# Loading x in the head of a hybrid decoder layer over two DMA queues

## The chip, the cores and the metric

The kernel runs on the 8 cores of one Trainium2 chip. Each core computes one of the eight prompt sequences and 16 of the 128 sample rows; the cores exchange nothing. The metric is the device time of the slowest core, in microseconds (us). A core has TensorE (matrix products), VectorE, ScalarE and GpSimd for elementwise work, SyncE for sending transfers, and 16 DMA engines that move the data of all its queues. In the profile PE is TensorE, PEld its weight loads, DVE VectorE, ACT ScalarE, POOL GpSimd and SP SyncE.

## The reference, cut to what matters

```
u = rmsnorm(x, g_norm)                       # x: 2048 x 1024 per core
z = u @ w_in                                 # 1024 x 5120
a_val, a_glu, a_gate, b_x, b_gate = split(z)
v  = a_val * sigmoid(a_glu)
v  = silu(layernorm(dwconv31(v))) * silu(a_gate)
xb = dwconv4(b_x)
yb = rglru(xb) * silu(b_gate)                # a gated linear recurrence
h  = x + concat(v, yb) @ w_out
y  = rmsnorm(h + (p @ w_pe) * sigmoid(h @ w_pg))
```

The change concerns only how x (stored as `xT_p`, features on the partitions) comes into memory for the first line.

## The kernel before, in words

The 2048 positions are cut into four tiles of 512 (`NT`, `TN`). Tile t of x is `xf[t]`, 128 partitions by 8 feature blocks by 512 positions in float32, 2 MB; it comes in two halves of four feature blocks, 1 MB each, each with a semaphore of its own (`d_x0[0]`, `d_x0[1]` for tile 0, `d_x[2 * t + half]` for the others). The weights `w_in` come as 40 pieces of 128 by 1024, sent by GpSimd (`cast(n)`, line 1200), whose transfers turn float32 into bfloat16 on the way, into a ring of eight buffers.

The order of the work is written out by hand for each engine, and each engine works through its list in order. What matters here is the head, before the unit loop that takes up most of the time:

- SyncE (lines 1387 to 1396) sends the constants `cst`, the two halves of tile 0, the sample rows `xs`, and `blk`. Then it waits until the first weight piece has landed (line 1393) and sends the six halves of tiles 1 to 3.
- GpSimd (from line 1277) waits for the first half of tile 0, sends four weight pieces with two small fills between them, sends `identb`, and then does `add_sq(1)` (three additions of squares), waits for `identb`, builds `diagB` from it (`diag_b(0)`), and does `add_sq(2)`, `cast(4)` and so on.
- ScalarE (from line 792) does three small functions for the decay, then `sq_x(0)`: eight squares, the first four after `d_x0[0]`, the others after `d_x0[1]` (line 673). Then come the sample's square, `root_x(0)` (logarithm and exponential for the inverse root), `sq_x(1)` and further tiles.
- VectorE adds part of the squares (`add_sq`, line 919) and, once `root_x(t)` is done, scales tile t to the bfloat16 `uT` (`uT_scale`, line 913).
- TensorE runs `xstat(0)` (line 394; a matmul with a matrix of ones sums the squares over the features; line 400 for the first four blocks of tile 0, line 403 for its two sums, lines 407, 409 and 410 for later tiles), `a_pair(0, 0)`, the sample's statistics, `xstat(1)`, `a_pair(1, 0)`, `a_pair(0, 1)`, `xstat(2)` and so on. `a_pair(c, nt)` (line 585) multiplies tile nt with two weight pieces, 16 matmuls on lines 593 and 595, and waits first for both pieces: the first two pieces sent for c = 0, the third and the fourth for c = 1.

The first matmuls of line 424 (`inproj`) are those of the first unit of the main stage, after all `a_pair` calls.

Of the kernel before, what the change touches and what calls it, by code (L numbers as in the profile page):

```python
# [20 lines left out]
NT = SEQ // TN  # L21
# [65 lines left out]
def build_nc():  # L87
    nc = bass.Bass("TRN2", target_bir_lowering=False)

    def din(name, shape):  # L90
        return nc.dram_tensor(name, shape, F32, kind="ExternalInput").ap()
# [4 lines left out]
    xT_p = din("xT_p", [128, 8 * SEQ])  # L96
# [33 lines left out]
    def at(name, off, shape, dt=F32):  # L130
        return nc.alloc_sbuf_tensor_at(name, shape, dt, offset=off)
# [62 lines left out]
    xf = [at(f"xf{t}", o_cv + 16 * KB1 * t, [128, 8, TN]) for t in range(NT)]  # L194
# [89 lines left out]
    def flat(t_):  # L284
        return t_[:].rearrange("p a b -> p (a b)")

    def xcols(kc, t, n=1):
        return slice((8 * t + kc) * TN, (8 * t + kc + n) * TN)

    def rows_of(c):  # L290
        return ret0[:] if c == 0 else cvb[:, 4 * c - 4:4 * c, 1, :]
# [17 lines left out]
    with ExitStack() as es:  # L309
# [3 lines left out]
        def sems(n, name):  # L313
            return [sem(f"{name}{i}") for i in range(n)]
# [3 lines left out]
        d_x0 = sems(2, "d_x0_")  # L318
        d_x = sems(8, "d_x")
# [28 lines left out]
        def piece_in(n):  # L348
            return d_cast[n % RING], 16 * (n // RING + 1)
# [317 lines left out]
        def _(act):  # L667
            def sq_x(t):
                if t >= 2:
                    act.wait_ge(e_xs, t - 1)  # L670
                for kc in range(8):
                    if kc % 4 == 0:
                        act.wait_ge(d_x0[kc // 4] if t == 0 else d_x[2 * t + kc // 4], 16)
                    act.activation(out=xsq[t % 2][kc][:], in_=xf[t][:, kc, :], func=AF.Square).then_inc(a_sqx, 1)
# [110 lines left out]
            def root_y(s):  # L785
# [3 lines left out]
                act.wait_ge(a_lny, s + 1 + (s == 3))  # L789
                act.activation(out=ps[:], in_=ps[:], func=AF.Exp, scale=-0.5).then_inc(a_rby, 1)  # L790

            act.wait_ge(d_cst, 16)
            act.activation(out=der[:, D_T0, :], in_=vecs_sb[:, V_LAM, :], func=AF.Abs).then_inc(a_dec, 1)
            act.wait_ge(a_dec, 1)
# [1 line left out]
            act.wait_ge(a_dec, 2)  # L796
            act.activation(out=der[:, D_T2, :], in_=der[:, D_T1, :], func=AF.Ln, bias=1.0).then_inc(a_dec, 1)
            sq_x(0)
            act.wait_ge(d_xs, 16)
            act.activation(out=xsqs[:], in_=xs[:], func=AF.Square).then_inc(a_smp, 1)  # L800
            root_x(0)
# [563 lines left out]
        @block.sync  # L1365
        def _(sp):
            def spread_v(c, g):
                sp.wait_ge(v_v, A_NO[(c, 3)] + 1)
                if c > 0:
                    sp.wait_ge(e_cv, 4 * (c - 1) + g + 1)  # L1370
                sp.dma_start(out=vI[:, g, 8:8 + TN], in_=vch[c % 2][32 * g:32 * g + 32, :, :]).then_inc(d_vI[g], 16)

            def return_v(c):
                for g in range(4):
                    sp.wait_ge(a_ln, 4 * c + g + 1)
                    sp.dma_start(out=rows_of(c)[32 * g:32 * g + 32, :, :], in_=cvb[:, 4 * c + g, 0, :]).then_inc(d_ret[c], 16)

            def load_hb(n):
                if n >= NHB:
                    sp.wait_ge(d_hb[n % NHB], 32)  # L1380
                sp.dma_start(out=hb[n % NHB][:], in_=xT_p[:, xcols(n % 8, n // 8)]).then_inc(d_hb[n % NHB], 16)

            def store_hb(n):
                sp.wait_ge(v_y, n + 1)
                sp.dma_start(out=yT_p[:, xcols(n % 8, n // 8)], in_=hb[n % NHB][:]).then_inc(d_hb[n % NHB], 16)

            sp.dma_start(out=cst_sb[:], in_=cst).then_inc(d_cst, 16)
            for k in range(2):
                sp.dma_start(out=xf[0][:, 4 * k:4 * k + 4, :],
                             in_=xT_p[:, xcols(4 * k, 0, 4)].rearrange("p (k s) -> p k s", k=4)).then_inc(d_x0[k], 16)  # L1390
            sp.dma_start(out=flat(xs), in_=xT_s).then_inc(d_xs, 16)
            sp.dma_start(out=blk32[:], in_=blk).then_inc(d_blk, 16)
            sp.wait_ge(*piece_in(0))
            for t in range(1, NT):
                for hf in range(2):
                    sp.dma_start(out=xf[t][:, 4 * hf:4 * hf + 4, :],
                                 in_=xT_p[:, xcols(4 * hf, t, 4)].rearrange("p (k s) -> p k s", k=4)).then_inc(d_x[2 * t + hf], 16)
            sp.wait_ge(p_zero, 2)
            for c in range(8):
                for g in range(4):  # L1400
                    spread_v(c, g)
            sp.wait_ge(e_cv, NU)
            sp.dma_start(out=flat(wdw_sb), in_=wdw).then_inc(d_wdw, 16)
            sp.wait_ge(v_stA2, 1)
            sp.dma_start(out=na_p, in_=flat(stA)).then_inc(d_out, 16)
            for c in range(8):
                return_v(c)
            sp.wait_ge(a_stB, 8)
            sp.dma_start(out=nb_p, in_=flat(stB)).then_inc(d_out, 16)
            sp.wait_ge(e_sz, max(DONE_NO[PIECES[n]] for n in range(len(PIECES)) if n % RING < 4) + 1)  # L1410
            sp.dma_start(out=sca_sb[:].rearrange("p a b c -> p (a b c)"), in_=scaT[:, 0:4 * NS * 30]).then_inc(d_sca, 16)
            sp.wait_ge(e_sz, 40)
            for n in range(4):
                load_hb(n)
            sp.wait_ge(v_mixB, NU)
            sp.dma_start(out=scb_sb[:].rearrange("p k c s -> p (k c s)"), in_=scbT).then_inc(d_sst, 16)
            sp.dma_start(out=flat(sh_sb), in_=shT).then_inc(d_sst, 16)
            for n in range(4, 8):
                load_hb(n)
            sp.wait_ge(v_smp, V_S["red3"])  # L1420
            sp.dma_start(out=sca_sb[:].rearrange("p a b c -> p (a b c)"), in_=scaT[:, 4 * NS * 30:]).then_inc(d_sca, 16)
            for n in range(8, 16):
                load_hb(n)
            sp.wait_ge(v_hst, 8)
            sp.dma_start(out=nh_p, in_=hst[:]).then_inc(d_out, 16)
            sp.wait_ge(v_smp, V_S["vs"])
            sp.dma_start(out=na_n, in_=flat(vs)).then_inc(d_out, 16)
            sp.dma_start(out=nb_n, in_=flat(bxs)).then_inc(d_out, 16)
            sp.wait_ge(v_smp, V_S["red7"])
            for n in range(16, NHB):  # L1430
                load_hb(n)
            for n in range(32):
                store_hb(n)
                if n % 2 == 1 and n >= 3 and n - 2 + NHB < 32:
                    load_hb(n - 3 + NHB)
                    load_hb(n - 2 + NHB)
                if n == 8:
                    sp.dma_start(out=na_s[:, :, :], in_=sca[:, 1:30, :], max_dma_last_dim=4096).then_inc(d_shift, 16)
                    sp.dma_start(out=nb_s[:, :, :], in_=scb[:, 1:3, :]).then_inc(d_shift, 16)
                if n == 16:  # L1440
                    sp.wait_ge(v_smp, V_S["h"])
                    sp.dma_start(out=nh_s, in_=flat(hs)).then_inc(d_out, 16)
            sp.wait_ge(v_smp, V_S["y2"])
            sp.dma_start(out=yT_s, in_=flat(xs)).then_inc(d_out, 16)
            sp.wait_ge(d_shift, 32)
            sp.wait_ge(d_out, 16 * 7)
            for k in range(NHB):
                sp.wait_ge(d_hb[k], 16 * (4 if k < 32 - NHB else 2))
# [74 lines left out]
```

## Time and profile before

| what | us |
|---|---|
| median of 3 runs | 672.96 |
| lowest, highest of these runs | 672.47, 674.95 |
| the profiled execution | 672.26 |
| span of its slowest core, core 0 (first to last instruction) | 670.7 |
| spans of the other cores | 663.7 to 670.4 |
| TensorE busy on core 0 | 612.7 (91% of the span) |
| VectorE, ScalarE, GpSimd busy | 430.4, 369.3, 173.7 |

The profile is of one execution, and rows are of core 0 unless they say otherwise. Times of a row count from the start of the core's span. "Busy" of TensorE includes matmuls that overlap, so it is no measure of its peak. The 16 DMA engines serve three kinds of queue: q0 is GpSimd's (software), q1 those of SyncE and ScalarE (hardware), and q8 and q14 load instructions.

### The profile page before, as it was taken

To read this page: it belongs to the slowest core of one execution; us is meant where nothing else is said; L and a number is where in the kernel's file an instruction comes from. 1 tells how busy PE (TensorE), PEld (TensorE's weight loads), DVE (VectorE), ACT (ScalarE), POOL (GpSimd) and SP (SyncE) were. 2 spreads that over 40 slices of the span, in tenths; PEclk is the share of its full clock that TensorE was granted. 3 is DMA by queue.
4 is the path that set the end of the run, shared out by engine and by line. 5 is a ranking of instruction groups with operands and counts; after the bars stand their busy time and mean duration, and the time that the engine had idled before them with its cause. 6 is when DMAs were issued, how large, how long until landed. Compare 5 with 4: busy or idle time off the path is not lost.

```text
span 670.7 us, 10935 instructions; the slowest of 8 cores (663.7 to 670.7 us)
## 1 busy us (share of the span) xinstructions
PE 612.7 (91%) x3186; PEld 278.0 (41%) x3186; DVE 430.4 (64%) x642; ACT 369.3 (55%) x593; POOL 173.7 (26%) x225
## 2 busy tenths in 40 slices
PE   3599899999999999999999668997999999999891
PEld 1243444444444444444444323443444444455340
DVE  0567257777777777776798965765347555636475
ACT  3485366667566675668687776781124343523252
POOL 1335112223223231131322556875400000000000
PEclk9889999999999999999999977998999999989997
DMA  8947522635425336251532754789921231570203
GB/s 174 299 128 111 106 52 51 103 57 83 75 50 96 53 57 111 50 96 26 99 71 48 123 113 100 123 146 274 267 68 17 90 130 18 118 224 1 98 32 129
DMA packets 41928, 68.17 MB, mean 102 GB/s; under 512 B 6960, under 2 KB 20656, under 8 KB 40832
## 3 DMA queue, kind: packets, MB, share of 16 engines
q0 software_dynamic: 19616, 28.88, 27.8%
q1 hardware_dynamic: 22256, 38.59, 19.1%
q8 instruction: 28, 0.46, 0.3%
q14 instruction: 28, 0.23, 0.1%
HBM read 79.15 MB, written 10.83 MB: 134 GB/s over the span
## 4 chain that ended last, share of the span: by engine, by line
PE 76%; DVE 9%; issue 5%; DMA 5%; ACT 4%; DVEq 0%; POOL 0%; SPq 0%; ACTq 0%; POOLq 0%
PE psg L424 27%; PE psg L458 8%; PE psg L521 7%; PE psg L510 7%; PE psg L508 6%; PE psg L485 6%; PE psg L448 4%; DMA xf<-xT_p 3%; PE psg L593 2%; PE psg L595 2%; PE psg L525 2%; DVE hb L1033 1%; DMA cvb<-cvb 1%; DVE xbh L938 1%; PE psg L466 1%
## 5 line engine op out<-in xcount | busy, mean ns | idle before, releaser
L424 PE MATMUL psg<-uT,ring 128*128 128x512 bf16 x896 | 206.6, 381 | 0.0
L424 PEld LDWEIGHTS psg<-uT,ring 128*128 128x128 bf16 x896 | 86.6, 98 | 103.3 <-issue 2.4
L1235 POOL TENSOR_TENSOR asq<-aa 128x512 f32<-128x512 f32 x32 | 33.3, 1040 | 237.7 <-ACT aa L730 237.7
L458 PE MATMUL psg<-vI,T 128*128 128x512 bf16 x288 | 66.8, 379 | 0.0
L510 PE MATMUL psg<-mixB,cvb 128*128 128x512 bf16 x256 | 62.9, 391 | 3.4 <-DVE cvb L1004 3.4
L485 PE MATMUL psg<-uT,ring 128*128 128x512 bf16 x256 | 59.6, 392 | 5.3 <-DVE ret L1004 4.6
L1010 DVE TENSOR_TENSOR hb<-psg,hb 128x512 f32<-128x512 f32 x32 | 22.0, 688 | 49.5 <-PE psg L508 49.5
L764 ACT ACTIVATE mixB<-hb 128x512 bf16<-128x512 f32 x24 | 15.1, 629 | 63.6 <-DVE hb L1010 63.6
L709 ACT ACTIVATE th<-psg 128x512 f32<-128x512 f32 x32 | 19.1, 597 | 54.9 <-PE psg L424 48.5
L1241 POOL TENSOR_TENSOR cv<-cv,accQ 128x512 f32<-128x512 f32 x32 | 39.7, 1272 | 9.6 <-DVE cv L997 9.5
L458 PEld LDWEIGHTS psg<-vI,T 128*128 128x128 bf16 x288 | 27.5, 97 | 32.9
L485 PEld LDWEIGHTS psg<-uT,ring 128*128 128x128 bf16 x256 | 24.9, 100 | 36.5 <-issue 10.0
L510 PEld LDWEIGHTS psg<-mixB,cvb 128*128 128x128 bf16 x256 | 25.5, 101 | 35.1 <-issue 8.1
L993 DVE SCALAR_TENSOR_TENSOR mixB<-xb,thg 128x512 bf16<-128x512 f32 x32 | 34.8, 1086 | 4.2 <-DVE xb L987 4.2
L771 ACT ACTIVATE thp<-psg 128x512 f32<-128x512 f32 x32 | 19.1, 597 | 30.7 <-PE psg L521 30.7
L716 ACT ACTIVATE cv<-psg,cst_sb 128x512 f32<-128x512 f32 x32 | 21.9, 685 | 23.7 <-PE psg L458 23.5
L987 DVE TENSOR_TENSOR_SCAN xb<-aa,xb,xb 128x512 f32<-128x512 f32 x24 | 30.8, 1284 | 6.1 <-DVE xb L982 6.1
L933 DVE TENSOR_SCALAR xb<-psg,cst_sb 128x512 f32<-128x512 f32 x32 | 24.0, 749 | 15.6 <-PE psg L448 15.6
L448 PE MATMUL psg<-bxt,diagB 128*128 128x512 bf16 x128 | 32.9, 379 | 0.0
L508 PE MATMUL psg<-cvb,wox 128*128 128x512 bf16 x128 | 32.9, 379 | 0.0
L1004 DVE TENSOR_TENSOR cvb<-psg,cvb 128x512 bf16<-128x512 f32 x28 | 18.9, 686 | 21.3 <-DMA cvb<-cvb 13.8
L962 DVE TENSOR_TENSOR accC<-cv,accC 128x512 f32<-128x512 f32 x31 | 22.2, 715 | 14.4 <-ACT cv L716 14.3
(215 smaller groups left out, 1089.0 us busy)
## 6 DMA issues: line engine op xcount, KB each, us to landing
ring<-w_in POOLq DMA_DIRECT2D x40, 256.0 KB, 6.8
T<-taps POOLq DMA_DIRECT2D x32, 288.0 KB, 4.4
xf<-xT_p SPq DMA_DIRECT2D x8, 1024.0 KB, 13.4
hb<-xT_p SPq DMA_DIRECT2D x32, 256.0 KB, 8.5
yT_p<-hb SPq DMA_DIRECT2D x32, 256.0 KB, 2.5
vI<-vch SPq DMA_DIRECT2D x32, 128.0 KB, 2.6
cvb<-cvb SPq DMA_DIRECT2D x28, 128.0 KB, 3.9
cvb<-w_out POOLq DMA_DIRECT2D x12, 256.0 KB, 6.1
```

The costliest lines, as they stand in the source:

```text
L424: i = pe.matmul(ps[:], lhsT=w[:, kc * 128:(kc + 1) * 128], rhs=uT[:, kc, nt * TN:(nt + 1) * TN], start=(kc == 0), stop=(kc == 7))
L448: i = pe.matmul(ps[:], lhsT=diagB[c % 2][:, k, :], rhs=bxt[:, nt * TN + k:nt * TN + k + TN], start=(k == 0), stop=(k == KB - 1))
L458: i = pe.matmul(ps[:], lhsT=T[i_ % NT_T][:, dq, :], rhs=vI[:, g, dq:dq + TN], start=(dq == 0), stop=(dq == 8))
L485: i = pe.matmul(ps[:], lhsT=slot_of(p)[:, kc * 128:(kc + 1) * 128], rhs=uT[:, kc, nt * TN:(nt + 1) * TN], start=(kc == 0), stop=(kc == 7))
L508: i = pe.matmul(rq(ps[:]), lhsT=wo(kc, m), rhs=vT(kc, s), start=(k == 0), stop=(k == 15))
L510: i = pe.matmul(ps[:], lhsT=wo(kc, m), rhs=mixB[:, kc - 8, s * TN:(s + 1) * TN], start=(k == 0), stop=(k == 15))
L521: i = pe.matmul(ps[:], lhsT=wpg(kc, m), rhs=h16(s, kc), start=(kc == 0), stop=(kc == 7))
L933: dve.tensor_scalar(out=xb[u % 4][:], in0=bank_of[("cb", u)][:], scalar1=vcol(V_BCB, u // 4), scalar2=None, op0=ALU.add).then_inc(v_xb, 1)
L987: dve.tensor_tensor_scan(out=h[:], data0=aa[u % 2][:], data1=h[:], initial=xb[(u - 1) % 4][:, TN - 1:TN] if nt > 0 else 0.0, op0=ALU.mult, ...
L993: dve.scalar_tensor_tensor(out=rq(mixB[:, c, nt * TN:(nt + 1) * TN]), in0=nat(h[:]), scalar=0.5, in1=rq(thg[u % 2][:]), op0=ALU.mult, op1= ...
L1235: pool.tensor_tensor(out=a2[u % 2][:], in0=aa[u % 2][:], in1=aa[u % 2][:], op=ALU.mult).then_inc(p_a2, 1)
L1241: pool.tensor_tensor(out=cv[:, n, :], in0=cv[:, n, :], in1=rstd[:], op=ALU.mult).then_inc(p_mul, 1)
```

## The change

Tile 0's second half is sent by ScalarE, as the first thing in its list, instead of by SyncE. The second halves of tiles 1 to 3 are sent by ScalarE too, after the eight squares of tile 0 and ahead of the sample's square and `root_x(0)`. SyncE sends only first halves, and before those of tiles 1 to 3 it waits for the second half of tile 0 (`d_x0[1]`) where it waited for the first weight piece. GpSimd's list, and its wait for the first half of tile 0, are as before. The amount of data and the size of each transfer are the same.

```diff
@@ ScalarE
+            act.dma_start(out=xf[0][:, 4:8, :],
+                          in_=xT_p[:, xcols(4, 0, 4)].rearrange("p (k s) -> p k s", k=4)).then_inc(d_x0[1], 16)
             act.wait_ge(d_cst, 16)
...
             sq_x(0)
+            for t in range(1, NT):
+                act.dma_start(out=xf[t][:, 4:8, :],
+                              in_=xT_p[:, xcols(4, t, 4)].rearrange("p (k s) -> p k s", k=4)).then_inc(d_x[2 * t + 1], 16)
             act.wait_ge(d_xs, 16)
@@ SyncE
             sp.dma_start(out=cst_sb[:], in_=cst).then_inc(d_cst, 16)
-            for k in range(2):
-                sp.dma_start(out=xf[0][:, 4 * k:4 * k + 4, :],
-                             in_=xT_p[:, xcols(4 * k, 0, 4)].rearrange("p (k s) -> p k s", k=4)).then_inc(d_x0[k], 16)
+            sp.dma_start(out=xf[0][:, 0:4, :],
+                         in_=xT_p[:, xcols(0, 0, 4)].rearrange("p (k s) -> p k s", k=4)).then_inc(d_x0[0], 16)
             sp.dma_start(out=flat(xs), in_=xT_s).then_inc(d_xs, 16)
             sp.dma_start(out=blk32[:], in_=blk).then_inc(d_blk, 16)
-            sp.wait_ge(*piece_in(0))
+            sp.wait_ge(d_x0[1], 16)
             for t in range(1, NT):
-                for hf in range(2):
-                    sp.dma_start(out=xf[t][:, 4 * hf:4 * hf + 4, :],
-                                 in_=xT_p[:, xcols(4 * hf, t, 4)].rearrange("p (k s) -> p k s", k=4)).then_inc(d_x[2 * t + hf], 16)
+                sp.dma_start(out=xf[t][:, 0:4, :],
+                             in_=xT_p[:, xcols(0, t, 4)].rearrange("p (k s) -> p k s", k=4)).then_inc(d_x[2 * t], 16)
```

## Rows read from the trace of the kernel before

**Rows 1.** Span of each core and its mean granted TensorE clock.
```profile
core 0: 670.7 us, clock 0.971
core 1: 667.1 us, clock 0.977
```

**Rows 2.** Timeline, first group of line 424, on core 0 and on core 1.
```profile
68.44 3.61 PE L424 MATMUL psg<-uT,ring 128*128 128x512 bf16 x16
...
64.73 3.61 PE L424 MATMUL psg<-uT,ring 128*128 128x512 bf16 x16
```

**Rows 3.** Timeline of core 0's head: start, duration, what, [idle before <- releaser].
```profile
1.50 0.89 SPq L1389 DMA_DIRECT2D xf<-xT_p  x2
...
8.94 2.19 ACT L674 ACTIVATE xsq<-xf 128x512 f32<-128x512 f32 x4 [2.95 <-DMA xf<-xT_p]
9.47 1.20 POOL L1203 DMA_DIRECT2D ring<-w_in  x2 [8.77 <-DMA xf<-xT_p]
...
9.72 5.84 PE L400 MATMUL psg<-xsq,ones 128*128 128x512 f32 x8 [9.72 <-ACT xsq L674]
...
11.80 0.56 POOL L1284 DMA_DIRECT2D identb<-ident  x1
...
14.25 2.19 ACT L674 ACTIVATE xsq<-xf 128x512 f32<-128x512 f32 x4 [3.13 <-DMA xf<-xT_p]
...
15.87 3.20 SPq L1396 DMA_DIRECT2D xf<-xT_p  x6
...
16.34 2.13 PE L403 MATMUL psg<-xsq,ones 128*128 128x512 f32 x4 [0.79 <-DVE xsq L922]
...
28.37 2.19 ACT L674 ACTIVATE xsq<-xf 128x512 f32<-128x512 f32 x4 [1.02 <-DMA xf<-xT_p]
...
29.62 2.73 DVE L922 TENSOR_TENSOR xsq<-xsq,xsq 128x512 f32<-128x512 f32 x2 [4.33 <-ACT xsq L674]
...
32.50 2.05 PE L409 MATMUL psg<-xsq,ones 128*128 128x512 f32 x2 [0.58 <-DVE xsq L922]
...
36.05 0.63 PE L593 MATMUL psg<-uT,ring 128*128 128x512 bf16 x1
...
38.80 1.28 POOL L1225 TENSOR_TENSOR xsq<-xsq,xsq 128x512 f32<-128x512 f32 x1 [6.99 <-ACT xsq L674]
...
43.91 1.02 PE L407 MATMUL psg<-xsq,ones 128*128 128x512 f32 x2
```

**Rows 4.** Transfers issued near 9.5, 11.3, 11.8, 15.9 us: KB each, us to landing.
```profile
ring<-w_in POOLq DMA_DIRECT2D x1, 256.0 KB, 6.3
...
ring<-w_in POOLq DMA_DIRECT2D x1, 256.0 KB, 9.5
identb<-ident POOLq DMA_DIRECT2D x1, 32.0 KB, 10.6
...
xf<-xT_p SPq DMA_DIRECT2D x1, 1024.0 KB, 9.2
```

**Rows 5.** Queues from 3-4, 11.5-12, 15-19, 19-20, 22-28, 475-478 us: packets, MB, share.
```profile
q1 hardware_dynamic: 11, 0.09, 103.9%
...
q0 software_dynamic: 6, 0.01, 29.7%
...
q0 software_dynamic: 338, 0.62, 108.6%
...
q1 hardware_dynamic: 8, 0.07, 20.4%
...
q1 hardware_dynamic: 272, 1.97, 98.5%
...
q1 hardware_dynamic: 101, 0.69, 68.9%
q0 software_dynamic: 102, 0.13, 37.2%
```

## The prediction

> **What bounds the kernel now.** I read the per-core spans first, then the first projection of the main stage on the same cores. Core 0 ends at 670.7 us and core 1 at 667.1, 3.6 us apart; their first group of 16 matmuls of line 424 starts at 68.44 and 64.73 us, 3.7 us apart [rows 1, 2]. So what the head gains or loses comes out at the end nearly one for one, and the slowest core is the one with the slowest head. From 36 us on TensorE is the bound, hence the question is when it gets there.
>
> The timeline of core 0 shows the head [rows 3]. Squares of tile 0's first half start at 8.94 us and of the second at 14.25: each is a transfer's landing. TensorE's sums for the statistics of tile 0 end at 16.34 + 2.13 = 18.5. SyncE issues tiles 1 to 3 at 15.87, when the first weight piece has landed. The second half of tile 1 is there at 28.37, its squares and VectorE's two additions follow (from 29.62), TensorE's statistics of tile 1 start their last two parts at 32.50, and `a_pair(1, 0)` (lines 593 and 595) starts at 36.05. From there to the statistics of tile 2 at 43.91 TensorE has no hole. So today the second half of tile 1, at 28.4, sets the end of the head.
>
> Behind it stand the 16 DMA engines. The issue rows give landings [rows 4]: the first weight piece 9.47 + 6.3 = 15.8 us, the fourth, issued just before `identb`, 11.3 + 9.5 = 20.8, `identb` 11.8 + 10.6 = 22.4, tile 1's first half 15.87 + 9.2 = 25.1. Four weight pieces are needed in the head: two for `a_pair(0, 0)` and two for `a_pair(1, 0)`. All land long before they are wanted, at 20.8 and 36.05. The queue rows say why [rows 5]: from 15 to 19 us the GpSimd queue (q0) alone moves packets, at 108.6%, although x has been issued at 15.87; SyncE's queue (q1) shows its first 8 packets in 19 to 20 us, and then x has the engines to itself (98.5% from 22 to 28 us). The kernel's wait at line 1393 in effect puts the weights first.
>
> **Prices.** A piece (256 KB written, 128 packets of 2 KB) costs 1.65 us of all engines: 338 packets in 4 us at 1.086 make 4 x 16 x 1.086 / 338 = 0.206 us a packet on one engine. A half of x (1 MB, 128 packets of 8 KB) costs 6 x 16 x 0.985 / 272 = 0.348 us a packet, 2.8 us a half; the landings at 25.1 and 28.4 are 3.2 apart; I take 3.0 [rows 3, 5]. How the queues share when both have work is not shown in the head, where one always came first. The nearest rows are from 475 to 478 us: 101 packets of the one and 102 of the other, about 7 KB and 1.3 KB each, shares 68.9% and 37.2% [rows 5]. They go packet for packet, so the queue with large packets gets more time. I take that: against one x queue weights get 0.206 / 0.554 = 37%, against two 0.206 / 0.902 = 23%, each x queue 39%.
>
> The page "DMA: Bandwidth & Descriptors" of the Trainium skill, section "Issuing engines are not separate DMA queues", says that starting transfers from several engines only saves the time to issue them. By it this change would be worth 0.4 us at most, and the trace agrees as far as it shows x alone on one queue filling the engines.
>
> **The change, part by part.**
> 1. Tile 0's second half goes out from ScalarE at about 1 us instead of SyncE at about 2, so both halves move together. Alone, the second would land 3.2 us after the first's 8.9, at 12.1; an earlier start takes some 0.5 off. Both land at 11.6 (bounds 10.6, and 14.2 as today). The first half is thus 2.7 us later and the second 2.6 earlier. Squares run from 11.6 to 16.0 (eight at 0.55). TensorE's sums start 0.8 us after the first square, at 12.4; they took 5.84 us on line 400 and 2.13 on line 403 [rows 3], so they end near 20.3 instead of 18.5, and ScalarE's logarithm comes right behind them. That costs nothing while tile 1 and the weights come later.
> 2. Three DMA instructions stand on ScalarE behind the squares of tile 0. SyncE's six took 3.20 us [rows 3], so three take 1.6, from 16.0 to 17.6. Behind them wait the sample's square and the logarithm at 20.4: hidden by the matmuls even if they take twice as long; past that each microsecond shows in tile 0, which still has room.
> 3. GpSimd waits for the first half, so the casts are issued at 12.1 to 14 instead of 9.5 to 11.8. Their first packets came 2.3 us after the issue (11.5 to 12 us holds the first six) [rows 3, 5]: 14.5.
> 4. SyncE waits for tile 0's second half only and issues its three halves at 11.7, before the casts. From idle engines x packets came within 1.5 us of the issue (11 packets from 3 to 4 us, issued at 1.50), so from 13.3. This is the heart of it: 3 MB of x go ahead of, and later beside, the weights.
> 5. ScalarE's three halves go out at 16.1; their first packets come between 17.7 (idle engines) and 19.8 (as at 15.87, where they took 3.7).
>
> Now the shares. x of SyncE has 1.2 us of work done at 14.5. Early arrival: at 17.7 it has 3.2 (its half of tile 1 landed), the casts 1.2. With three queues tile 1's second half needs 3.0 / 0.386 = 7.8 us: 25.5. The second piece (3.3 of work) comes at 17.7 + 2.1 / 0.228 = 26.9. SyncE's 9.0 are done at 32.7; the casts then have 4.6 of the 6.6 that four pieces need, and with 37% and then the whole finish at 38.0. Late arrival: tile 1 at 27.6, the second piece at 25.5, the fourth at 36.6. The slowest engine lags the mean by 0.5 to 1.8 us (x packets took over at 20, tile 1's first half landed 25.1 and not 23), so **the fourth piece lands between 37 and 40, I take 38.5**, where it was 20.8.
>
> What follows: `a_pair(0, 0)` waits for the second piece (27 to 28 instead of 20.8) and takes 4 us (two such pairs fill 36.05 to 43.91) or 5 at the lower clock, to 33; tile 1's second half lands at 27 to 28.5, and since GpSimd's additions are over by then, statistics of tile 1 follow directly, over at about 35.7. Then TensorE stands until 38.5. Sum on core 0: `a_pair(1, 0)` at 38.5 against 36.05, **+2.5 us**. `identb`, issued behind the casts, lands near 39 to 40 and GpSimd's additions for tile 2 stand behind it: they began at 38.80 and take 3.8 us (three of 1.28), so they move to 41 to 42 and end by 46, just when TensorE asks (43.91 + 2.5). No further term, but no slack either. Later x halves have time. The profiled execution takes 672.26 us, 1.6 beyond its span; with 2.5 it would be 674.8. The median of the runs is 672.96, so 675.5.
>
> **Rivals.**
> - *First issued, first served* (slower). The row from 15 to 19 us, weights alone with x waiting, speaks for it; the rows at 475 us speak against. Then SyncE's three halves pass first (13.3 to 22.3), four pieces to 28.9, `identb`, and ScalarE's half of tile 1 ends at 32.3, lands at 33.2. It decides as soon as that landing passes 29.5: the additions end 3.1 later, at 36.3, and the last two parts of the statistics take their 3.55: `a_pair(1, 0)` at 39.9, +3.9: 676.9. The same page, section "Queues, rings and completion order", has each engine take turns between its queues packet by packet; by that this rival falls.
> - *Equal time for each queue, or weights in time* (somewhat faster). With thirds the fourth piece is there at 33 to 34 and does not gate. Tile 1 at about 28 and early GpSimd additions let the last two parts start near 30.8 instead of 32.5: -1.9, 671.1. In favour: SyncE's transfers at 471 us were held back by weights, too.
> - *Every core like the fast ones*: the second half of tile 0 no longer fights the casts, the lag of the slow engines is gone, and core 0 behaves as core 1, 3.7 us earlier: 669.3 or less. Against it: 25 us of DMA work stand between 13 and 38 us in any order.
> - *Nothing moves*: the halves only trade places, 672.6 to 673.3.
>
> **How the numbers follow.** A measurement here tells about 0.5% (3.4 us) from no change. Forecast, packet for packet: 0.45, its own spread +0.8 to +4.5, of which three in ten lies over 3.4. First served: 0.15, mostly over. Equal time: 0.22, same. Like the fast cores: 0.08, faster. Nothing: 0.10. That makes faster 0.08, same 0.66, slower 0.26. The range takes equal time at its low end with 1 us to spare and the first-served case with 1.6: 670.0 to 678.5.
>
> **What the profile would show.** Right: both first squares of tile 0 between 11 and 12.5; casts landing 15 to 25 us after their issue, mixed with x; tile 1's second half near 28 or before; TensorE idle before line 593 at 38 to 39 with a weight piece as the releaser; span minus first line-424 group unchanged at 602. Wrong: the fourth piece landed before 35, or tile 1 after 30, or ScalarE late for the logarithm of tile 0 because of its DMA instructions.

## The result, and the profile after

The changed kernel is slower: 682.93 us (median of 5 executions, four of them 682.23 to 683.24) against 673.69 for the kernel before on the same chip (5 executions, 672.47 to 674.99). The ratio is 1.0129, 95% interval 1.0109 to 1.0150, so **9 us more**. One execution of 707.23 us, with four cores at a lower clock than the others, is left out of the ratio. The prediction had 675.5, and its range ended at 678.5.

The views follow in the order in which those of before were read. The spans, of the slowest core of before and of the slowest now:

```profile
core 0: 677.9 us, clock 0.969
...
core 6: 680.7 us, clock 0.964
```

The first group of line 424, on core 6 and on core 1 (for [rows 2]):

```profile
74.94 3.61 PE L424 MATMUL psg<-uT,ring 128*128 128x512 bf16 x16
...
76.21 3.61 PE L424 MATMUL psg<-uT,ring 128*128 128x512 bf16 x16
```

Over the eight cores this group starts at a median of 74.75 us (73.3 to 76.6), before at 65.7 (64.1 to 68.4): 9.0 us later. The median span grew by 10.0 us (668.2 to 678.2), so nearly the whole loss is made in the head. From this group to the end of the span it is 601 to 602 us on six cores, and was 600 to 603 before. On cores 0 and 6 it is 604.6 and 605.8. On core 6 most of that is clock (windows of core 6, then of core 5; columns: stretch, its length, then PE, PEld, DVE, ACT and POOL busy with counts, the granted clock, DMA share, GB/s):

```profile
642.30:645.70 3.40, 3.40 (x10) 1.21 (x8) 1.09 (x2) 0.50 (x1) 0.00 (x0) 0.50 0.59 214
...
642.30:645.70 3.40, 3.40 (x17) 1.55 (x16) 1.12 (x3) 0.22 (x1) 0.00 (x0) 1.00 0.51 182
```

Core 6 has this stretch at 0.50 alone, and another near 600 us that lasts 6.8 us there and 3.4 us on core 5: 6.8 us more at half speed, by my estimate some 3.4 us of time. Why the clock fell there is open. In each of the four executions of 682.23 to 683.24 us the slowest core has a mean clock of 0.964, the lowest of its execution. In this one, core 5 with 678.7 us would be the slowest without it, 8.0 us over the slowest of before.

The timeline of the head on core 6 (for [rows 3]; columns: start, duration, what, [idle before <- releaser]):

```profile
1.06 0.41 ACTq L792 DMA_DIRECT2D xf<-xT_p  x1
1.52 0.41 SPq L1393 DMA_DIRECT2D xf<-xT_p  x1
8.27 1.49 SPq L1399 DMA_DIRECT2D xf<-xT_p  x3
12.35 0.63 ACT L674 ACTIVATE xsq<-xf 128x512 f32<-128x512 f32 x1 [3.13 <-DMA xf<-xT_p]
12.62 0.33 ACTq L802 DMA_DIRECT2D xf<-xT_p  x1
12.87 1.20 POOL L1208 DMA_DIRECT2D ring<-w_in  x2 [12.17 <-DMA xf<-xT_p]
...
13.47 0.45 ACTq L802 DMA_DIRECT2D xf<-xT_p  x1
...
26.34 2.19 ACT L674 ACTIVATE xsq<-xf 128x512 f32<-128x512 f32 x4 [2.15 <-DMA xf<-xT_p]
...
32.97 0.58 PE L593 MATMUL psg<-uT,ring 128*128 128x512 bf16 x1 [12.22 <-DMA ring<-w_in]
...
39.09 1.10 PE L407 MATMUL psg<-xsq,ones 128*128 128x512 f32 x2
39.37 1.04 POOL L1224 TENSOR_TENSOR diagB<-identb,cst_sb 128x512 bf16<-128x512 bf16 x1 [12.17 <-DMA identb<-ident]
...
41.75 0.38 PE L593 MATMUL psg<-uT,ring 128*128 128x512 bf16 x1
```

Read it from the bottom. `a_pair(1, 0)` at 41.75 has no wait in brackets: TensorE simply comes to it late. What made it late is `a_pair(0, 0)` at 32.97, after 12.22 us of idling, with a weight piece as the releaser. Before, that step began at 18.5 to 20.8 us, now at 32.3 to 34.4 on all cores. Tile 1, which set the end of the head before (28.37 in [rows 3]), is there two microseconds earlier (26.34) and is not waited for. The windows of core 6 show the clock during the pause and after it (columns as above):

```profile
22.00:33.00 11.00, 0.03 (x1) 0.06 (x2) 6.94 (x11) 4.38 (x9) 3.75 (x3) 0.61 1.03 289
33.00:38.00 5.00, 5.00 (x12) 1.70 (x13) 0.00 (x0) 0.00 (x0) 0.00 (x0) 0.50 0.85 183
```

After a stretch in which it was busy for 0.03 us, TensorE starts at a granted clock of 0.50, the 1.2 GHz level, and `a_pair(0, 0)` takes 6.0 us (32.97 to 38.95), where two such calls, at the lower level only for their first 2 us, filled 7.9 [rows 3]. The statistics of tile 1 follow, 2.7 us, and that makes 41.75.

The landings, issues of 12 to 17 us on core 6 (for [rows 4]; KB of each, median us from issue to landing):

```profile
xf<-xT_p ACTq DMA_DIRECT2D x3, 1024.0 KB, 19.5
ring<-w_in POOLq DMA_DIRECT2D x4, 256.0 KB, 21.4
identb<-ident POOLq DMA_DIRECT2D x1, 32.0 KB, 24.0
```

A piece that landed after 6.3 to 9.5 us now takes 21, the median of four. The queues show why (for [rows 5]; core 6; q0 is GpSimd's and q1 SyncE's alone; ScalarE, which sent nothing in the head before, has a queue of its own, q10): 12 to 17 us, then 17 to 18, 18 to 24 and 26 to 30.

```profile
q1 hardware_dynamic: 251, 1.68, 100.7%
...
q0 software_dynamic: 3, 0.01, 3.2%
...
q1 hardware_dynamic: 99, 0.73, 41.2%
q10 hardware_dynamic: 95, 0.78, 39.8%
q0 software_dynamic: 96, 0.20, 19.9%
...
q10 hardware_dynamic: 107, 0.83, 66.2%
q0 software_dynamic: 105, 0.20, 28.0%
q1 hardware_dynamic: 29, 0.14, 10.1%
```

Two things are to be seen. The weights were issued from 12.87 us on, and until 17 us not one of their packets moves: SyncE's x, issued at 8.27, has the engines alone. ScalarE's x, issued from 12.62 on, does not move either: what is held back is whatever comes behind, not GpSimd's queue as such. From 18 us all three queues move packet for packet (99, 95, 96), and since an x packet takes longer, the weights get a fifth of the time until SyncE's x runs out and they get 28%. This is where the loss is made; which of the edit's parts does it, the runs below tell.

### The profile page after: what moved, and what is told of

The parts are those of the page before. It is cut to its first block, busy times and chain, and to the rows that moved or that the text cites. A ratio compares the mean times of both kernels' runs of the same rounds, so it can differ in the third digit from the quotient of the medians.

```text
span 680.7 us, 10935 instructions; the slowest of 8 cores (674.6 to 680.7 us)
## 1 busy us (share of the span) xinstructions
PE 614.6 (90%) x3186; PEld 278.2 (41%) x3186; DVE 430.7 (63%) x642; ACT 369.3 (54%) x593; POOL 173.2 (25%) x225
## 4 chain that ended last, share of the span: by engine, by line
PE 74%; DVE 9%; DMA 7%; issue 5%; ACT 4%; DVEq 0%; POOL 0%; ACTq 0%; SPq 0%; POOLq 0%
PE psg L424 27%; PE psg L458 8%; PE psg L510 7%; PE psg L508 6%; PE psg L521 6%; PE psg L485 4%; PE psg L448 3%; DMA ring<-w_in 3%; PE psg L593 3%; PE psg L595 2%; DMA cvb<-cvb 2%; DMA xf<-xT_p 2%; PE psg L525 2%; DVE hb L1038 1%; DVE xbh L943 1%
## 5 line engine op out<-in xcount | busy, mean ns | idle before, releaser
L424 PE MATMUL psg<-uT,ring 128*128 128x512 bf16 x896 | 206.6, 381 | 0.0
L1240 POOL TENSOR_TENSOR asq<-aa 128x512 f32<-128x512 f32 x32 | 33.2, 1039 | 237.7 <-ACT aa L730 237.7
L510 PE MATMUL psg<-mixB,cvb 128*128 128x512 bf16 x256 | 64.8, 399 | 4.2 <-DVE cvb L1009 4.2
L485 PE MATMUL psg<-uT,ring 128*128 128x512 bf16 x256 | 60.1, 394 | 4.9 <-DVE ret L1009 4.4
L593 PE MATMUL psg<-uT,ring 128*128 128x512 bf16 x64 | 25.7, 402 | 13.0 <-DMA ring<-w_in 12.2
L1009 DVE TENSOR_TENSOR cvb<-psg,cvb 128x512 bf16<-128x512 f32 x28 | 18.9, 687 | 22.1 <-DMA cvb<-cvb 20.1
## 6 DMA issues: line engine op xcount, KB each, us to landing
xf<-xT_p ACTq DMA_DIRECT2D x4, 1024.0 KB, 16.6
```

Source lines behind the costliest of these rows:

```text
L424: i = pe.matmul(ps[:], lhsT=w[:, kc * 128:(kc + 1) * 128], rhs=uT[:, kc, nt * TN:(nt + 1) * TN], start=(kc == 0), stop=(kc == 7))
L485: i = pe.matmul(ps[:], lhsT=slot_of(p)[:, kc * 128:(kc + 1) * 128], rhs=uT[:, kc, nt * TN:(nt + 1) * TN], start=(kc == 0), stop=(kc == 7))
L510: i = pe.matmul(ps[:], lhsT=wo(kc, m), rhs=mixB[:, kc - 8, s * TN:(s + 1) * TN], start=(k == 0), stop=(k == 15))
L593: iv = pe.matmul(ps_v[:], lhsT=slot_of(nv)[:, kc * 128:(kc + 1) * 128], rhs=uT[:, kc, nt * TN:(nt + 1) * TN], start=(kc == 0), stop=(kc == 7))
L1240: pool.tensor_tensor(out=a2[u % 2][:], in0=aa[u % 2][:], in1=aa[u % 2][:], op=ALU.mult).then_inc(p_a2, 1)
```

## The experiments

Two theories. **S**: x that is issued ahead of the weights delays their first packet, and two x queues then leave them a fifth of the time; the late second piece is the whole loss. **Q**: it is the two queues as such (halves mixed, tile 0's start lost), whatever the order. Each time stands as a ratio to the kernel before on the same chip, with its 95% interval. "Pair 0" and "pair 1" are the starts of `a_pair(0, 0)` and `a_pair(1, 0)` over the cores; before they are 18.5 to 20.8 and 32.0 to 36.1.

**1. Only the wait.** In the kernel before:

```diff
-            sp.wait_ge(*piece_in(0))
+            sp.wait_ge(d_x0[1], 16)
```

> The kernel before, with one line of the change: SyncE waits for the second half of tile 0 instead of the first weight piece before it sends all six halves of tiles 1 to 3. Theory S (the weights are starved because x of tiles 1 to 3 goes ahead of them): here the casts are still issued at 9.5 us, before x can be (11.7 to 14.3), so they stay first; time within 1.5 us of before, a_pair(0, 0) still starts near 19 to 21 us. Rival G (waiting for x instead of for a weight piece is what costs): +5 us or more.

Measured: 673.22 us, 0.999 [0.997, 1.001]. Pair 0 at 18.9 to 20.9. With x on one queue, each core's weights (issued at 8.4 to 11.8) still stand ahead of the x that SyncE issues at 11.4 to 13.5, 1.0 us or more behind that core's fourth piece. The wait alone costs nothing.

**2. Only tile 0 split.** In the kernel before, only the first added DMA, and SyncE sends tile 0's first half alone.

> The kernel before, with only tile 0's second half moved to ScalarE. Theory S: the first half lands near 12 us instead of 9, casts are issued 3 us later but still ahead of x of tiles 1 to 3 (issued near 17 to 18); tile 1's second half lands near 30; +0.5 to +3 us over before. Rival T (the late first half, with the casts behind it, is what costs): +6 to +9 us, the whole loss.

Measured: 675.47 us, 1.0034 [1.002, 1.0047], 2.2 us. The first half lands some 3 us later (11 to 12.6), so weights, and x behind the first piece, go out later (SyncE at 15.5 to 18.5), and pair 1 moves to 34.9 to 38.8. Core 1:

```profile
18.54 3.41 SPq L1397 DMA_DIRECT2D xf<-xT_p  x6
...
28.87 2.19 ACT L674 ACTIVATE xsq<-xf 128x512 f32<-128x512 f32 x4 [6.86 <-DMA xf<-xT_p]
31.96 2.19 ACT L674 ACTIVATE xsq<-xf 128x512 f32<-128x512 f32 x4 [0.91 <-DMA xf<-xT_p]
```

**3. Everything split, weights first.** The changed kernel, both engines waiting for the first piece:

```diff
             sq_x(0)
+            act.wait_ge(*piece_in(0))
             for t in range(1, NT):
...
-            sp.wait_ge(d_x0[1], 16)
+            sp.wait_ge(*piece_in(0))
```

> The changed kernel, with SyncE and ScalarE both waiting for the first weight piece before they send halves of tiles 1 to 3, so x goes over two queues but behind the casts. Theory S: as e2, +0.5 to +3 us over before, a_pair(0, 0) starts near 22 us. Rival Q (two x queues side by side cost by themselves, by mixing halves of later tiles into tile 1): +4 us or more with a_pair(0, 0) on time.

Measured: 678.41 us, 1.0075 [1.0054, 1.0096], 5.1 us. Pair 0 is in time (21.6 to 22.8), as S says, but the loss over experiment 2 is 2.9 us more, which is Q's share: on two queues the halves of tile 1 land together. Core 5, where one group of eight squares replaces the two groups of four above:

```profile
30.71 4.27 ACT L674 ACTIVATE xsq<-xf 128x512 f32<-128x512 f32 x8 [9.04 <-DMA xf<-xT_p]
...
36.30 2.05 PE L407 MATMUL psg<-xsq,ones 128*128 128x512 f32 x2 [7.91 <-POOL xsq L1235]
```

GpSimd's additions could no longer begin on the first half while the second moved. Pair 1 begins at 37.4 to 41.4.

**4. Only SyncE waits for the first piece** (the second edit of experiment 3 alone).

> The changed kernel, with only SyncE's wait for the first weight piece restored; ScalarE still sends its three halves at 12 us, with the casts. Theory S: one x queue against the casts, 37% for them by packets instead of about 20%: second piece lands near 25 us instead of 32 to 34, +1 to +5 us over before, clearly less than the whole change's +9. Rival T: the whole +9.

Measured: 683.21 us, 1.0139 [1.0122, 1.0156], 9.9 us: no better than the change, and a miss. Core 4:

```profile
12.38 0.33 ACTq L802 DMA_DIRECT2D xf<-xT_p  x1
12.64 1.20 POOL L1208 DMA_DIRECT2D ring<-w_in  x2 [11.94 <-DMA xf<-xT_p]
...
25.12 1.64 SPq L1399 DMA_DIRECT2D xf<-xT_p  x3
30.28 0.58 PE L593 MATMUL psg<-uT,ring 128*128 128x512 bf16 x1 [10.59 <-DMA ring<-w_in]
35.13 4.27 ACT L674 ACTIVATE xsq<-xf 128x512 f32<-128x512 f32 x8 [14.09 <-DMA xf<-xT_p]
```

ScalarE's x was issued 0.26 us before the weights, and that was enough: their first packets show at 18 us, 5.7 us after their issue, then the queues alternate. Core 4, 12 to 18 us, 18 to 19, 19 to 24:

```profile
q10 hardware_dynamic: 133, 1.06, 55.6%
...
q0 software_dynamic: 7, 0.01, 8.5%
...
q10 hardware_dynamic: 130, 0.97, 74.5%
q0 software_dynamic: 131, 0.25, 31.5%
```

The first piece, now late, holds SyncE back until 25, so tile 1's first half is late too. The queues share as in theory S; I had overlooked who waits for that piece.

**5. Only ScalarE waits for the first piece** (the first edit of experiment 3 alone).

> The changed kernel, with ScalarE waiting for the first weight piece before it sends the second halves of tiles 1 to 3; SyncE still sends the three first halves at 8 to 10 us. Theory S (every x transfer that goes ahead of the casts makes them share packet for packet): one x queue against the casts, first piece near 20 to 22 us, second near 25 to 27; then x in two queues. a_pair(0, 0) starts at 25 to 28 us, a_pair(1, 0) at 37 to 41; +2 to +6 us over before. Rival A (only ScalarE's early halves are to blame, since the kernel with SyncE gated lost everything): +2 us, as with tile 0 split alone.

Measured: 675.3 us against 672.45, 1.0041 [1.0027, 1.0055], 2.8 us. Pair 0 at 26.5 to 28.8, but by another cause: ScalarE's logarithm of tile 0 stands behind its wait (24.2 to 26.6). Two thirds of the loss are gone, but the run does not tell the theories apart, as the wait brings its own price and its own relief.

**6. The weights ahead of all x.** The changed kernel, with

```diff
-            pool.wait_ge(d_x0[0], 16)
             cast(0)
             cast(1)
+            pool.wait_ge(d_x0[0], 16)
```

> The changed kernel, with the first two weight pieces sent by GpSimd at once instead of after tile 0's first half; pieces three and four and the identity as before. Theory S: a_pair(0, 0) starts near 23 us instead of 32 to 34, although x still goes out early on two queues; the third and fourth piece are starved as before and land near 36 to 40, so a_pair(1, 0) starts at 37 to 41 instead of 40 to 43: 1 to 4 us of the 9 come back. Rival L (the loss comes from x or from ScalarE's list, not from weights): no change against the changed kernel, or worse by the 3 us by which tile 0 lands later.

Measured: 674.59 us, 1.0033 [1.0021, 1.0045], 2.1 us. **Seven of the nine microseconds are back**, with both x queues as in the change. That speaks for S: it is the place of the first two pieces. Pair 0 at 23.6 to 25.6, as expected. Pair 1 at 34.0 to 36.1 is earlier than expected (37 to 41), as the last piece landed at 33.9 to 35.9 us and not at 36 to 40, and more came back than the 1 to 4 us that were expected. Core 4, where the third and fourth piece, issued at 13.23 behind x, are now the late ones:

```profile
23.61 0.38 PE L593 MATMUL psg<-uT,ring 128*128 128x512 bf16 x1 [2.35 <-DVE uT L921]
...
34.33 0.38 PE L593 MATMUL psg<-uT,ring 128*128 128x512 bf16 x1 [2.17 <-DMA ring<-w_in]
```

**7 and 8. Weights by need, one x queue.** Experiment 1, and GpSimd sends the third and fourth piece only after tile 1's first half (7); besides, SyncE sends tiles 2 and 3 only after the third piece (8):

```diff
+            pool.wait_ge(d_x[2], 16)
             cast(2)
             cast(3)
...
             for t in range(1, NT):
+                if t == 2:
+                    sp.wait_ge(*piece_in(2))
```

> The kernel before (one x queue), SyncE waiting for tile 0's second half, and GpSimd sending the third and fourth weight piece only when tile 1's first half has landed. Theory S: tile 1 lands 3 to 4 us earlier (25 instead of 28 on slow cores), but the two late pieces must share with tiles 1 to 3, 37% for them, and land 9 to 10 us after their issue, near 31 to 33: a_pair(1, 0) at 31 to 33 us, -3 to +1 us against before. Rival (first issued, first served): the pieces wait behind all of x, to 38 us or more, +3 us.

> As the one with late pieces, and SyncE sends tiles 2 and 3 only when the third weight piece has landed, so each transfer goes out in the order of need: tile 0, two pieces, tile 1, two pieces, tiles 2 and 3. Theory S: tile 1 lands at 22 to 25, the fourth piece at 27 to 29, a_pair(1, 0) starts at 29 to 32 us; -2 to -4 us against before. Rival (the waits between the steps leave the DMA engines idle and tile 2 late): +0 to +3 us, with statistics of tile 2 later than 43 us.

Measured: 7 gives 676.38 us, 1.0051 [1.0033, 1.0069], 3.9 us slower, a miss; 8 gives 669.93 against 672.45, 0.9958 [0.9944, 0.9971], **2.5 to 2.8 us faster** (by the medians and by the ratio). In 7 tile 1 came as hoped (22.3 to 24), but the pieces ran into the delay of theory S, with what was left of six halves of x on a single queue ahead of them. Core 1, the timeline, and the queues from 21 to 26 us and from 26 to 27:

```profile
21.41 1.06 POOL L1203 DMA_DIRECT2D ring<-w_in  x2 [10.57 <-DMA xf<-xT_p]
...
37.30 0.58 PE L593 MATMUL psg<-uT,ring 128*128 128x512 bf16 x1 [7.16 <-DMA ring<-w_in]
```

```profile
q1 hardware_dynamic: 210, 1.56, 99.4%
...
q1 hardware_dynamic: 34, 0.19, 70.0%
q0 software_dynamic: 19, 0.04, 26.4%
```

So the delay needs no second x queue. In 8 only the rest of tile 1 stands ahead of the pieces (40 to 71 packets of x), their first packets show 1.2 to 1.9 us after the issue, and pair 1 begins at 27.8 to 30.3. Some cores then wait for tile 2, as core 3:

```profile
37.41 2.19 ACT L674 ACTIVATE xsq<-xf 128x512 f32<-128x512 f32 x4 [2.12 <-DMA xf<-xT_p]
```

**9, 10 and 11. The issue times as predicted.** The prediction had ScalarE's halves issued at 16.1 (really 12.6 to 13.5) and SyncE's at 11.7 (really 8.3). The changed kernel with ScalarE waiting for its eight squares (9), with SyncE waiting for tile 0's other half too (10), with both (11):

```diff
             sq_x(0)
+            act.wait_ge(a_sqx, 8)
...
+            sp.wait_ge(d_x0[0], 16)
             sp.wait_ge(d_x0[1], 16)
```

> The changed kernel, with ScalarE waiting until its eight squares of tile 0 are done before it sends the second halves of tiles 1 to 3, at 16 to 17 us instead of 12 to 13: where the prediction had put them. Theory S: the casts share with one x queue until about 20 us (37%) and with two after it; the second piece lands 1 to 3 us sooner (30 to 33 instead of 32 to 34), and 1 to 3 us of the 9 come back. Rival (when ScalarE sends does not matter, since SyncE's three halves are first anyway): the same time as the changed kernel within 1 us.

> The changed kernel, with SyncE waiting for both halves of tile 0, so it sends tiles 1 to 3 near 12 us instead of 8 to 10: where the prediction had put them. Theory S: there is no backlog of x when the casts are issued, so their first packets come near 14.5 us instead of 17, the second piece lands near 30 instead of 33; tile 1 is later but does not gate; 1 to 3 us of the 9 come back. Rival (the engines stand idle for 2 us more, and the total of the work sets the end): 1 to 2 us worse than the changed kernel.

> Both waits together: SyncE's sends at 12 us and ScalarE's at 16 to 17 us, the two issue times that the prediction assumed. Theory S with the prediction's shares: casts first at 14.5 us, second piece near 27 to 29, fourth near 38, a_pair(1, 0) at 38 to 40: +2 to +4 us over before. If it stays at +7 or more, the issue times were not what failed, and the shares were.

Measured, against 674.4: 9 gives 679.98, 1.0088 [1.0073, 1.0103]; 10 gives 684.79, 1.0159 [1.0141, 1.0177]; 11 gives 682.34, 1.0122 [1.0106, 1.0139]. ScalarE's early issues cost some 3 us (9). Taking SyncE's early issue away gave nothing back, against what theory S had expected, and seems to cost up to 2 us more (10; 1.0159 against 1.0129, but the intervals touch and the chips differ): the x that goes out before 12 us uses engines that no weight piece asks for yet. And with both issue times as predicted (11) the loss is still 8.2 us, not 2 to 4: **the issue times were not what the prediction failed on.** Core 5 of experiment 11, and its queues from 13 to 19 and from 19 to 20 us:

```profile
12.91 1.27 SPq L1401 DMA_DIRECT2D xf<-xT_p  x3
13.40 1.20 POOL L1209 DMA_DIRECT2D ring<-w_in  x2 [12.71 <-DMA xf<-xT_p]
...
37.08 0.59 PE L593 MATMUL psg<-uT,ring 128*128 128x512 bf16 x1 [15.44 <-DMA ring<-w_in]
```

```profile
q1 hardware_dynamic: 140, 1.10, 60.6%
...
q0 software_dynamic: 6, 0.01, 6.5%
```

Issued half a microsecond behind x, the weights show their first packets 6 us after their issue. The engines are not full all that time: the 140 packets all move from 15 us on (90.8% from 15 to 19), and from 13 to 15 nothing moves.

**12. A shorter hold.** Experiment 8 with `sp.wait_ge(d_x[3], 16)` for tile 2 instead of the third piece.

> The kernel by need, with SyncE sending tiles 2 and 3 when tile 1 has landed (22 to 25 us) instead of the third weight piece (24 to 26.5). Theory S: the third and fourth piece are then on their way and at most the last one shares; tile 2 lands 1 to 2 us sooner, which the slow cores waited for (37 us); 0 to 2 us faster than the kernel by need, 3 to 5 faster than before. Rival: the fourth piece is starved again and a_pair(1, 0) starts past 32 us; no gain over before.

Measured: 670.87 against 674.4, 0.9947 [0.9932, 0.9963], 3.5 us faster than the kernel before. Pair 1 at 29.0 to 31.8. It ran on another chip than experiment 8, and their intervals overlap, so which of the two is better stays open.

## Why the prediction was wrong

The direction was right, and so was half of the mechanism: 3 MB of x go ahead of and beside the weights, and the queues share packet for packet once all move. It gave +2.5 us for what measured +9, because the weights' start and the last wait were wrong. By its own steps:

- *Step 1, both halves of tile 0 at 11.6:* half right. SyncE's landed at 12.2. ScalarE's, issued 0.46 us earlier and not behind `cst`, landed at about 8.2 (7.1 us after its issue), which is what let SyncE issue at 8.27. The sharing that the step assumed did not come: SyncE's half, issued at 1.52, shows its first packet of x at 5.96, when 115 of the 128 packets of ScalarE's half were through.
- *Step 5 (with 2), ScalarE's halves at 16.1:* wrong, they were issued at 12.6 to 13.5, during the squares. Worth some 3 us (experiment 9). The logarithm of tile 0 was not held up (20.85).
- *Step 3, first packets of the weights 2.3 us after their issue, at 14.5:* **this is the step that failed.** With the megabytes of x ahead it is 4.6 to 5.2 us on the eight cores of the changed kernel, 4.1 to 4.7 in experiment 7, and up to 6.4 in experiments 4 and 11. The figure of 2.3 was taken where only the rest of one half of x stood ahead, and ran out. Two windows show it: core 0 before, from the first piece's issue at 9.47 to its first packet at 11.77, and core 6 of the changed kernel, from 12.62, when ScalarE issues, to 17:

```profile
q1 hardware_dynamic: 246, 0.62, 101.3%
...
q1 hardware_dynamic: 194, 1.46, 99.8%
```

The prediction had the same delay in its own rows, 15.87 to 19 us, and took it for x behind weights alone.

- *The shares:* 23% and 39% twice were predicted, 19.9, 41.2 and 39.8% measured; against one x queue 37% predicted, 28% measured here and 31.5% in experiment 4. Beside other queues a packet of x took 0.40 us (41.2% of 6 us and 16 engines for 99 packets) and not 0.348. The 0.206 of a weight packet counts 35 small packets among its 338, so it is a little low. The term for the second piece, with the 23% of the prediction: by 17.7 the casts had 0 and not 1.2 us of work done, and 1.2 / 0.228 is 5.3 us, which takes 26.9 to 32.2; it landed at 32.7. Counted in packets: q0 had moved 263 by 30.5 us (3, 96, 43 from 24 to 26, 121 from 26 to 30.5), of the 256 that two pieces need, and the landing came 2.2 us behind that mean. A lag of the slowest engine had been allowed for the fourth piece, not for this one.
- *What sets the end:* the fourth piece at 38.5 was forecast as the last wait. It was the second piece, by 33: from there TensorE's own work, at the 1.2 GHz level to 38, filled the time to 41.75. The step "`a_pair(0, 0)` at 27 to 28, over at 33" thus missed by 6 us, 5 of start and 1 of its own length (6.0 for 5). The fourth piece landed at 38.9 and hid behind it. That this is the forecast 38.5 is in part luck: the pieces began 3 us late, and SyncE's x, which had passed them, was out of their way sooner (30.9 instead of 32.7).
- *What follows:* `identb` at 39.2 was right (39 to 40), so was tile 1 at 26.3 (forecast 25.5 to 28). GpSimd's additions cost little: from pair 1 to line 424 it is 33.2 us on core 6, against 32.4 on core 0 before.

Of the rivals, *first issued, first served* had half of it: x does pass first for some 5 us, and then the queues alternate. Its time, 676.9, was too low as well, since it took tile 1 for the last wait. *Equal time* fell by the shares, *nothing moves* and *every core like the fast ones* by the time.

The page "DMA: Bandwidth & Descriptors" of the Trainium skill, section "Issuing engines are not separate DMA queues", holds that starting transfers on more engines only saves issue time. For the rate the trace agrees (100.7% with one x queue from 12 to 17 us). By the rule a second queue could only gain, and here the measurement decides against it: experiment 3 lost 2.9 us over experiment 2 by the second queue alone. The section "Queues, rings and completion order" has each DMA engine take turns between its queues by the packet, and with 99, 95 and 96 packets the trace agrees, once all three are under way.

## What to carry to other kernels

In a head that is bound by transfers, list for each transfer who waits for it and what will have been issued when it goes out; a small transfer that is needed first must be issued before the megabytes (0.3 to 0.5 us behind them was already too late, experiments 4 and 11) and must not depend on one of them. Spreading the large transfers over two queues took time from the small-packet queue here (a fifth instead of 28 to 32%) and made halves land together that were wanted one after the other. What did pay here was holding back what is not wanted yet (experiments 8 and 12).

## What the runs showed of the hardware that was not expected

- A transfer issued behind x of another queue shows its first packet 3.8 to 6.9 us after its issue (all cores of the changed kernel and of experiments 4, 5, 7, 9, 10 and 11). Counted from the packets, 137 to 203 packets of x pass in between, 9 to 13 for each of the 16 engines. Where less x was left (41 to 66 packets before), the first packet came when it ran out, after 1.4 to 2.3 us; with only small transfers ahead (experiments 2 and 3) after 1.4 to 3.0. It is not a trait of GpSimd's queue: ScalarE's halves, issued at 12.0 to 13.3 behind SyncE's, waited 3.6 to 4.6 us, and SyncE's half of tile 0, issued 0.46 us behind ScalarE's, 4.4 to 5.5 (98 to 116 packets). What holds them is not visible in the profile, so the mechanism stays open.
- From then on the queues alternate by the packet, not by bytes or time: 131 weight packets of 0.25 MB beside 130 of x with 0.97 MB got 31.5% against 74.5%.
- DMA instructions in ScalarE's list run ahead of its activations: the three behind eight squares were issued at 12.62 to 13.47, while the squares lasted until 16.6. Only a wait on their count (experiment 9) put them behind.
- Two equal halves sent 0.46 us apart from two engines hardly shared: they landed at 8.2 and 12.2 us.
